# Two attention heads at a time in the hybrid layers of a fused transformer kernel

## What was changed

The 24 heads of a hybrid layer become 12 pairs, in the order A, C of stride 1, B, C of strides 4 and 16. The two heads of a pair use partitions 0 to 63 and 64 to 127, and their score and value matmuls are issued alternately into different PSUM banks (for values, into different partitions of the same bank). The transposed weights of kinds A and B go to the banks of the pair's own scores, and ScalarE alone copies them back, over the untransposed ones in SBUF. The panels of the projection are multiplied one 128-column tile at a time, and tiles stand on both sides of the transposes. The low parts of the four panels b_q and b_g are made by GpSimd. VectorE's rounds for kind B, the masks, the swaps and several buffers move with the order.

```diff
-                    panel(stage, *part(name, c0, n))
+                    panel(stage, *part(name, c0, n), low="POOL" if name in ("b_q", "b_g") else "DVE")
...
+            L.pairs = ([("A", ti, 0) for ti in range(3)] + [("C", ti, 0) for ti in range(2)] + [("B", ti, 0) for ti in range(3)]
+                       + [("C", ti, g) for g in (1, 2) for ti in range(2)])
+
+
+            L.beside = {
+                -1: ([("c_q", 0, (0, 1))], []),
+                0: ([("c_k", 0, (0, 1))], [("b_g", 256, (0,))]),
+                1: ([("b_q", 0, (0, 1))], [("b_q", 256, (0,))]),
+                2: ([("b_q", 256, (1,))], [("b_q", 256, "turn"), ("c_v", 0, (0,))]),
+                3: ([("c_v", 0, (1,))], [("b_g", 0, (0,))]),
+                4: ([("b_g", 0, (1,))], [("c_q", 256, (0,))]),
+                5: ([("c_q", 256, (1,))], [("c_k", 256, (0,))]),
+                6: ([("c_k", 256, (1,))], [("c_v", 256, (0, 1))]),
+                7: ([("c_v", 256, "turn")], [("c_q", 512, (0, 1))]),
+                8: ([("c_k", 512, (0, 1))], [("c_v", 512, (0,))]),
+                9: ([("c_v", 512, (1,))], [("c_v", 512, "turn")]),
+                10: ([("m_g", 0, (0, 1))], [("m_g", D, (0,))]),
+                11: ([("m_g", D, (1,))], [("c_g", 0, (0, 1))]),
+                12: ([], []),
+            }
...
+                def scores(p):
+
+                    kind, ti, g = L.pairs[p]
+                    if p:
+                        for x in range(2):
+                            q.wait_ge(*at("scores_taken", stage, p - 1, x))
+                    if p > 1:
+                        for x in range(2):
+                            q.wait_ge(*at("turned_taken", stage, p - 2, x))
                     wait_ready(kind, g)
                     if kind == "C":
                         for n in range(NT):
-                            if g == 0:
-                                lo, k0 = 0 if n == 0 else P * (2 * n - 1), P * max(n - 1, 0)
-                                for u in range(1 if n == 0 else 2):
-                                    m = e.matmul(flat[:, lo + u * P:lo + u * P + P], L.cq[g][r0:r0 + HD, ti, n * P:(n + 1) * P],
+                            lo, k0, nk = n * P, n * P, 1
+                            if g == 0 and n:
+                                lo, k0, nk = P * (2 * n - 1), P * (n - 1), 2
+                            for u in range(nk):
+                                for x in range(2):
+                                    r0, o = x * HD, L.score_at(p, x) + lo + u * P
+                                    m = e.matmul(flat[:, o:o + P], L.cq[g][r0:r0 + HD, ti, n * P:(n + 1) * P],
...
+                        for x, n in ((0, 1), (1, 3), (0, 3), (1, 2), (0, 2), (1, 0), (0, 0), (1, 1)):
+                            if (x, n) == (1, 1):
+
+                                q.wait_ge(*at("scores_begun", stage, p))
+                            r0, o = x * HD, L.score_at(p, x) + ROW_OF[x][n]
+                            m = e.matmul(flat[:, o:o + P * (n + 1)], L.q_of(kind, ti)[r0:r0 + HD, n * P:(n + 1) * P],
+                                         L.k_of(kind, 2 * ti + x)[:, 0:P * (n + 1)], start=True, stop=True)
+                            if (x, n) == (0, 1):
+                                m.then_inc(*q.up(s_attend, "scores_begun", stage, p))
+                    m.then_inc(*q.up(s_attend, "scores", stage, p))
+
+                def turn_weights(p):
+                    for x in range(2):
+                        q.wait_ge(*at("weights", stage, p, x))
+                    if p:
+                        for x in range(2):
+                            q.wait_ge(*at("turned_taken", stage, p - 1, x))
+                    if p + 1 < n_pairs and L.turned_at(p, 0) == 0:
+
+                        for x in range(2):
+                            q.wait_ge(*at("scores_taken", stage, p + 1, x))
+                    shared = L.pairs[p][0] != "C"
+                    for x in range(2):
+                        blocks = L.turns(p, x)
+                        for i, (src, dst) in enumerate(blocks):
+                            o = L.turned_at(p, x) + dst
+                            m = e.transpose(flat[:, o:o + P], L.SS[2 * (p % 2) + x][:, src:src + P], ident[:, :])
+                            if (x, i) == ((1, 1) if shared else (0, len(blocks) - 1)):
+                                m.then_inc(*q.up(s_turn, "weights_turned", stage, p, 0))
+                    m.then_inc(*q.up(s_turn, "weights_turned", stage, p, 1))
+
+                def values(p):
+                    kind, ti, g = L.pairs[p]
+                    for x in range(2):
+                        q.wait_ge(*at("turned_taken", stage, p, x))
+                    if kind == "A":
+                        q.wait_ge(*at("av", stage, 0))
+                        q.wait_ge(*at("av", stage, 256))
+                    elif kind == "B":
+                        q.wait_ge(*at("bv", stage))
+                    else:
                         q.wait_ge(*at("cv", stage, g))
-                    if i and i // 2 * 2 == i:
-                        q.wait_ge(*at("out_taken", stage, i - 1))
+                    if p:
+                        q.wait_ge(*at("out_taken", stage, p - 1))
+                    w = [L.SS[2 * (p % 2) + x] for x in range(2)]
                     if kind == "C":
                         for n in range(NT):
                             terms = [(n, n * P)]
                             if g == 0:
                                 terms = [(n, 2 * n * P)] + ([(n - 1, (2 * n - 1) * P)] if n else [])
                             for u, (kt, o) in enumerate(terms):
-                                m = e.matmul(psum[r0:r0 + HD, OUT, n * P:(n + 1) * P], L.cv[g][:, kt, h * HD:(h + 1) * HD], L.PT[:, o:o + P],
-                                             start=u == 0, stop=u == len(terms) - 1, skip_group_check=True)
+                                for x in range(2):
+                                    h = 2 * ti + x
+                                    m = e.matmul(psum[x * HD:(x + 1) * HD, OUT, n * P:(n + 1) * P], L.cv[g][:, kt, h * HD:(h + 1) * HD], w[x][:, o:o + P],
+                                                 start=u == 0, stop=u == len(terms) - 1, skip_group_check=True)
                     else:
                         for kt in range(NT):
-                            m = e.matmul(psum[r0:r0 + HD, OUT, kt * P:S], L.v_of(kind, h, kt), L.PT[:, COL_AT[kt]:COL_AT[kt] + S - P * kt],
-                                         start=kt == 0, stop=kt == NT - 1, skip_group_check=True)
-                    m.then_inc(*q.up(s_attend, "head_out", stage, i))
-
-                def fill(i):
-                    if i not in L.fills:
-                        return
-                    what, name, c0 = L.fills[i]
-                    if what == "tokens":
-                        b = product_tokens((stage, name, c0), H, hr, PANEL)
-                        free_pair(b, ("cv", stage, c0 // PANEL))
-                        return
-                    b = columns(name, c0, (P,) if (name, c0) == ("b_g", 256) else (P, P))
-                    free_pair(b, {"rope": ("roped_in", stage, name, c0), "gate": ("gate", stage, name, c0), "merge": ("merge_gate", stage, name, c0),
-                                  "turned": ("cv_columns", stage, c0, 1)}[what])
-
-                def fill_rest(i):
-                    if i not in L.fills:
-                        return
-                    what, name, c0 = L.fills[i]
-                    if (name, c0) == ("b_q", 256):
-                        b = base_of["bv_turned", stage] = take_pair()
+                            for x in range(2):
+                                c = COL_OF[x][kt]
+                                m = e.matmul(psum[x * HD:(x + 1) * HD, OUT, kt * P:S], L.v_of(kind, 2 * ti + x, kt), w[x][:, c:c + S - P * kt],
+                                             start=kt == 0, stop=kt == NT - 1, skip_group_check=True)
+                    m.then_inc(*q.up(s_attend, "head_out", stage, p))
+
...
+                def panel_tiles(name, c0, ms):
+
+                    key, what = (stage, name, c0), L.what(name, c0)
+                    i, w, total = w_views(*key)
+                    n = total // KD
+                    wv = [x[:, :total].rearrange("p (k n) -> p k n", n=n) for x in w]
+                    if 0 in ms:
+                        take(i)
+                        base_of[key] = 6
+                    wait_panel(i)
...
+                    for m in ms:
+                        wait_free(6 + m)
...
+                        for k in range(KD):
+                            for h in range(2):
+                                for step in hr(k, h):
+                                    q.wait_ge(*at(*step))
+                            for a, b in COMBOS:
+                                mm = e.matmul(psum[:, 6 + m, :], wv[a][:, k, m * P:(m + 1) * P], H[b][:, k, :],
```

(233 more changed lines are left out.)

283 lines of the change are left out of this document (144 added, 139 removed).

## The computation

```python
# 512 tokens, width 1024. A first block of two layers (four gated feed-forward
# layers, stick-breaking attention, a linear recurrence) comes first; then two
# hybrid layers, each of which is:
h = rmsnorm_2(x, norm_g)
proj = h @ w_in
(a_q, a_k, a_v, a_g, b_q, b_k, b_v, b_g, i_q, i_k, i_w,
 c_q, c_k, c_v, c_g, m_g) = jnp.split(proj, IN_OFFSETS, axis=-1)
ya = moba_attention(rope(a_q), rope(a_k), a_v)          # kind A: 6 heads of 64
yb = dsa_attention(rope(b_q), rope1(b_k), b_v,          # kind B: 6 heads, one k and v,
                   rope(i_q), rope1(i_k), i_w)          #   128 keys kept per token
yc = dilated_mixture(rope(c_q), rope(c_k), c_v)         # kind C: 3 groups of 4 heads,
                                                        #   strides 1, 4 and 16
ya, yb, yc = ya * silu(a_g), yb * silu(b_g), yc * silu(c_g)
gates = sigmoid(m_g).reshape(bsz, seq, 3, D_MODEL)
merged = gates[:, :, 0] * (ya @ w_br_a) + gates[:, :, 1] * (yb @ w_br_b) + gates[:, :, 2] * (yc @ w_br_c)
return x + merged @ w_out
```

## The kernel as it stood

| | |
|---|---|
| median of 3 runs | 3378.89 us (3375.52 to 3392.6) |
| profiled execution | 3381.35 us, span 3379.6 us |
| TensorE busy over the span | 3220.0 us, 95% |
| VectorE / ScalarE / GpSimd busy | 1769.8 / 1168.1 / 167.5 us |
| 2190 to 2500 us (heads of the first hybrid layer) | TensorE 277.81 of 310 us, VectorE 183.51, ScalarE 132.02, granted clock 0.93 |
| 2840 to 3150 us (heads of the second) | TensorE 282.99 of 310 us, VectorE 193.50, ScalarE 131.75, granted clock 0.95 |
| 2850 to 2900 us (inside kind A of the second) | TensorE 44.85 of 50 us, VectorE 45.50, granted clock 0.90 |
| scores of kinds A and B, two tiles' rows of line 1048 | 32.0 + 27.7 us busy |
| values of kind C, two rows of line 1082 | 26.6 + 8.7 us busy |
| scores of kind C, lines 1044 and 1041 | 18.5 + 16.4 us busy |

### Its profile

The page is one execution under the profiler, slowest core; times in us unless marked ns, Lnnn a source line. Parts: engine busy times, 40 slices in busy tenths (PEclk is TensorE's granted clock), DMA queues, the critical chain, the costliest instruction groups (busy, mean ns, idle before and its releaser), DMA issues.

```text
span 3379.6 us, 38726 instructions
## 1 busy us (share of the span) xinstructions
PE 3220.0 (95%) x16353; PEld 2662.9 (79%) x16353; DVE 1769.8 (52%) x2488; ACT 1168.1 (35%) x1532; POOL 167.5 (5%) x228
## 2 busy tenths in 40 slices
PE   6999999999999999999999998889989998899899
PEld 5888888798888888887888887656768886567688
DVE  6545543355555543367632346875553458755534
ACT  4222356532223223247421233333442332335322
POOL 0000012200000000012000000000000010000000
PEclk8999999999999999999999998989989999899899
DMA  6555421135554432232222322221212232222132
GB/s 220 185 189 191 133 88 51 38 113 176 194 178 150 162 125 93 88 110 71 92 91 96 100 75 82 80 74 53 67 58 92 81 95 76 69 63 70 56 100 69
DMA packets 287270, 354.23 MB, mean 105 GB/s; under 512 B 9546, under 2 KB 263290, under 8 KB 287098
## 3 DMA queue, kind: packets, MB, share of 16 engines
q1 hardware_dynamic: 287098, 351.75, 32.1%
HBM read 336.52 MB, written 2.10 MB: 100 GB/s over the span
## 4 chain that ended last, share of the span: by engine, by line
PE 84%; DVE 9%; ACT 4%; issue 1%; DMA 1%; POOL 1%; SPq 0%; DVEq 0%; ACTq 0%; POOLq 0%
PE psum L594 56%; PE psum L753 6%; PE psum L711 3%; PE psum L1181 3%; PE psum L635 2%; PE psum L615 2%; PE psum L1048 2%; PE psum L1086 2%; PE psum L851 1%; DVE w_low L1772 1%; PE psum L1064 1%; DVE area L2239 1%; DVE psum L1921 1%; PE psum L560 1%; DVE h_low L1931 1%
## 5 line engine op out<-in xcount | busy, mean ns | idle before, releaser
L594 PE MATMUL psum<-h_high,w_high 128*128 128x512 f32 x2400 | 947.8, 395 | 27.9 <-DVE y_plain L2206 11.6
L594 PE MATMUL psum<-h_low,w_high 128*128 128x512 f32 x2400 | 941.0, 392 | 0.0
L594 PE MATMUL psum<-h_high,w_low 128*128 128x512 f32 x2400 | 940.2, 392 | 0.0
L1772 DVE TENSOR_TENSOR w_low<-raw,w_high 128x2048 fp32r<-128x2048 f32 (+2 forms) x246 | 547.6, 2235 | 301.0 <-ACT w_high L1239 300.8
L1239 ACT CAST w_high<-raw 128x2048 fp32r<-128x2048 f32 (+3 forms) x254 | 464.5, 1841 | 521.5 <-DMA raw<-in_ffn_w_gu 234.6
L594 PEld LDWEIGHTS psum<-h_high,w_high 128*128 128x128 f32 x2400 | 454.1, 189 | 131.9 <-DVE y_plain L2206 12.1
L594 PEld LDWEIGHTS psum<-h_high,w_low 128*128 128x128 f32 x2400 | 453.9, 189 | 97.3
L594 PEld LDWEIGHTS psum<-h_low,w_high 128*128 128x128 f32 x2400 | 454.1, 189 | 94.9 <-issue 1.0
L594 PE MATMUL psum<-y_high,w_high 128*128 128x512 f32 x592 | 232.9, 393 | 7.5 <-DVE y_low L1958 3.6
L2044 DVE TENSOR_TENSOR area<-area,psum 128x512 f32<-128x512 f32 x88 | 60.2, 684 | 340.1 <-PE psum L594 331.7
L594 PE MATMUL psum<-y_high,w_low 128*128 128x512 f32 x592 | 231.4, 391 | 0.0
(11 more groups left out here) (301 smaller groups left out, 4584.4 us busy)
## 6 DMA issues: line engine op xcount, KB each, us to landing
raw<-in_ffn_w_gu SPq DMA_DIRECT2D x88, 1024.0 KB, 5.6
raw<-in_mod_w SPq DMA_DIRECT2D x64, 1024.0 KB, 5.0
raw<-in_w_in SPq DMA_DIRECT2D x64, 1024.0 KB, 5.2
raw<-in_ffn_w_down SPq DMA_DIRECT2D x32, 1024.0 KB, 7.4
raw<-in_ffn_w_down SPq DMA_DIRECT2D x16, 768.0 KB, 4.7
raw<-in_sb_w_qkv SPq DMA_DIRECT2D x12, 1024.0 KB, 5.1
area<-area SPq DMA_DIRECT2D x92, 128.0 KB, 2.3
raw<-in_lru_w_in SPq DMA_DIRECT2D x10, 1024.0 KB, 5.3
```

The costliest lines, as they stand in the source:

```text
L594: mm = e.matmul(psum[0:width, base + m, :], wv[a][:, at_k, c0:c0 + width], X[b][:, k, :], start=(at_k == 0 and (a, b) == (0, 0)), stop=(at ...
L1772: e.tensor_tensor(w_low[raw_at[m]][:, :n], raw[raw_at[m]][:, :n], w_high[x % NW][:, :n].bitcast(F32), ALU.subtract).then_inc(*q.up(s_low, ...
```

## Timing with the edit

Faster: a run takes 1.1% less time than it did.

The changed kernel takes 3343.85 us (median of 4 runs, 3337.69 to 3350.82) where the kernel before takes 3381.86 us in the same comparison (median of 4 runs): the ratio is 0.9885, with a 95% interval of 0.9851 to 0.9919. That is 38 us less, where 89 us less was forecast. Up to 2130 us the two traces are alike (TensorE busy 1258.93 and 804.59 us before, 1258.89 and 804.45 us after, in the same two stretches), so all that differs lies in the hybrid layers.

A forecast was written before the change was run, and what follows sets the result against it. The prediction took TensorE to bound the heads' stretches; 79 us saved by pairing plus 10 us net from waits, clock and added work made 89 us less, 3290 us, range 3252 to 3332.

The forecast's parts named there:

- What bounds the kernel: In the two stretches where the heads run, TensorE is the bound, busy 561 of 620 us; its matmul cost counts almost in full.
- The saving by pairs: In the heads' scores and values, running two half-array heads together removes serial matmul time, 79 us in all.
- the scores of kinds A and B: Scores of 12 pairs at about 3.5 us instead of 4.84 us each, saving 16 us.
- The values of kinds A and B: Values of 12 pairs save 2.37 us each, 28 us; heads run at a low clock, worth another 5 us.
- Kind C: Of this kind's 70 us of scores and values, nearly half, about 30 us, should go.
- The waits: TensorE's 59 us of waits in the heads' stretches mostly get cover from projection tiles; 10 us net gain, clock included.
- The clock: In the heads' stretches, a steadier TensorE may see its clock reduced less; counted within the 10 us net gain.
- The way to the other side: VectorE sets the pace in kind A: 5 us new wait per pair step, 120 us, ending near 3420 us; chance of slower 0.05.

## Review

### Why the prediction had the right direction and more than twice the gain

**The main cause.** The change was forecast at 3290 us and took 3343.85 us. Pairing saved more of TensorE's time than forecast (112.1 us, not 79), and new waits with the slower matmuls beside them took two thirds of it back: a projection tile cannot start because VectorE or ScalarE has not yet emptied its PSUM bank. TensorE's idle time in the hybrid layers grew from 93.1 to 144.4 us, and the projection took 24.0 us more. With the same work, but the product of gate and sigmoid done before the next pair's scores and maxima (and one sigmoid before the exponentials), the kernel took 3306.12 us; with ScalarE also emptying every finished tile before the exponentials it took 3287.61 us, and the idle time was 96.2 us, nearly that of before. So the place of a few short instructions in two engines' order is what hid the gain. That the last kernel comes within 3 us of the forecast is partly luck. By its trace the pairs save 109.8 us and not 79, and the waits give no gain: its idle time is 3.1 us above that of the kernel before.

**What bounds the kernel: right.** The forecast took TensorE to be the bound in the heads' stretches. The parts of the trace outside the hybrid layers did not move, and what was taken from TensorE's waits came off the end. Between the changed kernel and the one with both reorderings, TensorE's idle time fell by 48.2 us (144.4 to 96.2) and its busy time by 15.4 us (1070.6 to 1055.2), and the span is 63.6 us shorter.

**The saving by pairs: right mechanism, undersized.** It was put at 79 us from the stick-breaking attention of the first block, where two heads in different halves of the array run together. Scores and values fell from 207.2 to 95.1 us, by 112.1 us. The largest error was in the scores of kinds A and B: 16 us forecast, 36.7 us measured (69.1 to 32.4 us). A pair's scores were priced at 3.5 us, as in the stick-breaking attention, where the pair's first matmul runs alone and its partner then waits 0.27 us for ScalarE. In the hybrid layers both heads' scores start together, and a pair at the full clock took 2.43 us, as much as one head (2.70 us in the mean of the 12 pairs, some of them at the lower clock). The values of kinds A and B took 67.9 us for 24 heads before, 2.83 us each, and now 28.49 us for 12 pairs, 2.37 us each, the price of the full clock: 39.4 us saved, where 28 us and a further 5 us for the clock were forecast. Kind C saved 36.0 us against 30. Issued one head after the other within the same pairs, scores and values took 152.2 us and the kernel 3386.47 us, so the alternation carries the whole net gain of the change. The Trainium skill, page "TensorE: Matmul & The Clock Gate", section "Part 3: Packing small matmuls — row/col tiling", says that matmuls which fill only a part of the array run concurrently when each is given its own tile of it; the trace agrees, with 2.38 us for the values of two heads and 2.37 us for those of one before.

**The waits: the step that failed.** The forecast said that the tiles of the projection on both sides of the transposes would cover the waits, and counted 10 us of net gain for waits and clock. Measured was a loss: 51.3 us more idle time, and 24.0 us more for the projection. The cover worked for the heads' own instructions, whose waits fell from 50.8 to 33.1 us. But the forecast looked at the waits that those tiles hide and not at what the tiles themselves need, a free bank, and the waits of the projection rose from 24.0 to 82.1 us. All panels pass through the two banks that scores, weights and values leave free. That was so before the change too, and so was the wait for a gate's product, twice, 11.6 us in all. In the changed kernel only the values and scores of one pair, 4.8 us of work, stand between such a tile and the next that wants its bank, while VectorE first does the maskings and maxima of two heads instead of one. In the second hybrid layer one such gate was ready for VectorE at 2845.3 us, when ScalarE's sigmoid had ended. VectorE came to it at 2859.63 us, after two maskings, the maxima and a rotation, and TensorE stood from 2849.3 to 2860.4 us. Four such waits are 38.4 us, eight for ScalarE's copies of rotated panels 20.3 us. The Trainium skill, page "TensorEngine Tiling (Array Packing)", section "Gotcha 1: PSUM Pressure", warns that row tiling raises the pressure on PSUM since row tiles write to different banks. This case agrees as far as the scores go, which take five banks for a pair and took three for one head. The two banks of the panels did not get fewer, and the 38 us that came back were a matter of when they are emptied.

**The clock: the other half of the same step.** The forecast hoped that the clock would be reduced less. In the heads' stretch of the first hybrid layer the granted clock went from 0.93 to 0.88 and in that of the second from 0.95 to 0.89, and projection of the same panels took 709.9 us in place of 685.9. Behind the 11.14 us wait the matmuls ran 0.43 us apart for 4.4 us, then 0.23 us: about ten of them were 0.2 us late each. With the two groups of waits shortened, the projection took 688.3 us, nearly as little as before the change. A wait on TensorE thus costs more than its length, here about 2 us more for 11.14 us.

**The way to the other side.** The strongest rival of the forecast was that VectorE sets the pace in kind A, with a new wait of 5 us at each step and a kernel of 3420 us. VectorE's work is indeed what most of the long waits end with, but its total does not set the pace: its busy time was 696.1 us in the hybrid layers of the changed kernel and 697.5 us in the one that took 38 us less. What counted is which of its instructions comes first.

**GpSimd's part: even.** The change also gave GpSimd the low parts of four panels, and the forecast gave that no price. With VectorE making those low parts again the kernel took 3337.21 us (3343.85 and 3341.94 us were measured for the change), and with the gates moved forward 3304.16 against 3306.12 us. In neither pair are the intervals apart.

### What to carry to other kernels

In this kernel, pairing half-array matmuls gave back nearly all of the second head's time, but only where they alternate. The price per pair can be read from a place in the kernel that already does it, once you have checked that nothing there runs alone that would not here: that made 3.5 us out of 2.43 us. Then ask what the shorter engine will meet next: list each resource that its following instruction needs, a free PSUM bank above all, and look at where in the queue of the emptying engine that release stands. On engines that work in order, put the short instruction that frees a bank for the bounding engine ahead of the long ones that nobody waits for yet, and count a wait of TensorE with the slow matmuls that follow it (here 11.14 us and about 2 us more).

### What the runs showed of the hardware that was not expected

Two heads in different halves of the array, issued back to back and not alternating, already cost less than two single heads: 3.93 us for the values of a pair against 4.74 us. No run shows where in the pair the 0.81 us are saved. And a subtraction of 128x2048 on GpSimd (4.54 us; VectorE takes 2.28 us for it) held up an addition of 128x512 on VectorE that began 0.15 us after it: the addition took 4.93 us in place of 0.69 us. So work given to GpSimd is not simply taken off VectorE. Here none of it was: VectorE was busy 1753.2 us with GpSimd making the low parts of those panels and 1751.8 us without. The Trainium skill, page "GPSIMD Engine Reference", section "8. Key points", names VectorE instructions in a 2-port perf mode or with two inputs in SBUF as those that contend with GpSimd. The addition has two such inputs, and the trace agrees. An instruction with one tensor input, of only 128x4, was held up as well: it took 4.45 us beside such a subtraction in place of 0.17 us. Whether it ran in a 2-port mode the trace does not show.
